# The first two weight granules taken by k-tiles, x split two granules ahead, identity transposes at the start, small loads later

### What does this kernel compute?

```python
D_MODEL, SEQ = 4096, 256
def hybrid_layer(x, w_in, conv_w, pos_k, w1_k, w2_k, pos_v, w1_v, w2_v, w_out, ln_g, ln_b):
    proj = jnp.einsum('btd,df->btf', x, w_in)
    (h, bg, cg, z_conv, q, k_cmp, v_cmp, k_slc, v_slc, k_win, v_win,
     z_att, gate_logits) = jnp.split(proj, split_at, axis=-1)
    y_conv = short_conv_mixer(h, bg, cg, conv_w) * jax.nn.silu(z_conv)
    y_att = nsa_mixer(q, k_cmp, v_cmp, k_slc, v_slc, k_win, v_win, gate_logits,
                      pos_k, w1_k, w2_k, pos_v, w1_v, w2_v) * jax.nn.silu(z_att)
    mixed = jnp.concatenate([y_conv, y_att], axis=-1)
    out = jnp.einsum('btf,fd->btd', mixed, w_out)
    return layer_norm(DEEPNORM_ALPHA * x + out, ln_g, ln_b)
```

### What does the change do?

- The first two granules are loaded as two halves of one k-tile each (256 KB), each half is split by itself, and TensorE takes them half by half: for a k-tile the products with x's high part, then those with its low part, then, after the first half, the transposes of the next piece of x.
- The order of the first loads is: first half of granule 0, x piece 0, second half, x piece 1, the two halves of granule 1, x piece 2, granule 2, x piece 3, and so on.
- The splitting engines take x's pieces 0 and 1 between the halves of granules 0 and 1, piece 2 behind granule 2, then granule 3, and from there piece i + 2 ahead of granule i + 3 (before: piece i + 1).
- TensorE makes 12 transposes of the identity into a bank that is not in use ahead of x's first transposes, and 4 behind them.
- GpSimd waits for the end of granule 1 before it issues its small loads.

```diff
 # SyncE
+            def load_halves(n):
+                for k, done in ((0, half_landed[n]), (1, landed[n])):
+                    sp.dma_start(raw[n][:, k * W:(k + 1) * W],
+                                 w_in[(n * GK + k) * P:(n * GK + k + 1) * P, C_KCMP:C_KCMP + W]
+                                 ).then_inc(done, 16)
+                    if n == 0 and k == 0:
+                        x_piece(0)
+                x_piece(n + 1)
...
-            for n in range(PRO):
+            for n in range(HALVES):
+                load_halves(n)
+            for n in range(HALVES, PRO):
                 if n >= RING:
                     sp.wait_ge(s_lo, n - AHEAD)
-                if n == 0:
-                    x_piece(0)
                 first_loads(n)
-                for q in range(1, XP):
-                    if q == n + XA or n == 0 and q < XA:
-                        x_piece(q)
+                if n + 1 < XP:
+                    x_piece(n + 1)
 # GpSimd
+            pool.wait_ge(s_used, HALVES)
             for i in range(2):
                 for a in range(P // DC):
                     pool.dma_start(pos_sb[a * DC:(a + 1) * DC, i],
 # ScalarE (VectorE likewise, with low parts)
-            x_high(0)
-            for n in range(AHEAD):
+            def split_half(n, k, ready, done):
+                cols = slice(k * W, (k + 1) * W)
+                act.wait_ge(ready, 16)
+                act.activation(w_hi[n][:, cols], raw[n][:, cols], ACT.Copy).then_inc(done, 1)
+
+            for n in range(HALVES):
+                split_half(n, 0, half_landed[n], half_hi)
+                x_high(n)
+                split_half(n, 1, landed[n], s_hi)
+            for n in range(HALVES, AHEAD):
                 split(n)
+                x_high(n)
             for i in range(PRO):
-                if i < XP - 1:
-                    x_high(i + 1)
+                if AHEAD <= i + HALVES < XP:
+                    x_high(i + HALVES)
...
 # TensorE
+            def first_granule(n):
+                for k, done in enumerate((half_lo, s_lo)):
+                    pe.wait_ge(done, n + 1)
+                    if k == 0:
+                        pe.wait_ge(xt_h, n + 1)
+                    wh, wl = w_hi[n][:, k * W:(k + 1) * W], w_lo[n][:, k * W:(k + 1) * W]
+                    for t in range(TT):
+                        xh = xt_hi[:, GK * n + k, t * P:(t + 1) * P]
+                        pe.matmul(bank[t][:, :], xh, wl, start=n == 0 and k == 0, stop=False)
+                        pe.matmul(bank[t][:, :], xh, wh, start=False, stop=False)
+                    if k == 0:
+                        pe.wait_ge(xt_l, n + 1)
+                    for t in range(TT):
+                        xl = xt_lo[:, GK * n + k, t * P:(t + 1) * P]
+                        mm = pe.matmul(bank[t][:, :], xl, wh, start=False, stop=False)
+                    if k == 0:
+                        x_transposes(n + 1)
+                mm.then_inc(s_used, 1)
+
             pe.wait_ge(s_const, 1)
+            for _ in range(WARM[0]):
+                transpose(bank[2][:, 0:P], ident[:, :])
             x_transposes(0)
+            for _ in range(WARM[1]):
+                transpose(bank[2][:, 0:P], ident[:, :])
+            for n in range(HALVES):
+                first_granule(n)
...
-            chunk_granules(0, 0, 0, xt_hi, xt_lo, 0, chunk0_steps)
+            chunk_granules(0, 0, 0, xt_hi, xt_lo, 0, chunk0_steps, HALVES)
```

More of the change, by code:

```diff
@@ L71 @@
 XP = GC
-XA = 2
+HALVES = 2
+WARM = (12, 4)
 XS = 8
@@ L268, in build @@
         landed = [sem(f"landed{i}") for i in range(RING)]
+        half_landed = [sem(f"half_landed{i}") for i in range(HALVES)]
+        half_hi, half_lo = sem("half_hi"), sem("half_lo")
         s_hi = sem("s_hi")
@@ L751, in _, with split_half @@
             dve.memset(as_f32(vc[:, :, :]), 0.0).then_inc(vc_0, 1)
-            x_low(0)
-            for n in range(AHEAD):
+            def split_half(n, k, high, done):
+                cols = slice(k * W, (k + 1) * W)
+                dve.wait_ge(high, n + 1)
+                low(w_lo[n][:, cols], raw[n][:, cols], w_hi[n][:, cols], done)
+            for n in range(HALVES):
+                split_half(n, 0, half_hi, half_lo)
+                x_low(n)
+                split_half(n, 1, s_hi, s_lo)
+            for n in range(HALVES, AHEAD):
                 split(n)
+                x_low(n)
             for i in range(PRO):
-                if i < XP - 1:
-                    x_low(i + 1)
+                if AHEAD <= i + HALVES < XP:
+                    x_low(i + HALVES)
                 if i == GC:
@@ L1115, in a_transposes, with chunk_granules @@
                     last.then_inc(a_ps, 1)
-            def chunk_granules(base, g, per, hi, lo, pair, steps):
-                for j in range(GC):
+            def chunk_granules(base, g, per, hi, lo, pair, steps, j0=0):
+                for j in range(j0, GC):
                     steps(j)
```

### What did one profiled run look like?

The page is one execution under the profiler, slowest core; times in us unless marked ns, Lnnn a source line. Parts: engine busy times, 40 slices in busy tenths (PEclk is TensorE's granted clock), DMA queues, the critical chain, the costliest instruction groups (busy, mean ns, idle before and its releaser), DMA issues.

```text
span 1758.3 us, 24157 instructions
## 1 busy us (share of the span) xinstructions
PE 1735.9 (99%) x7879; PEld 1441.2 (82%) x7879; DVE 1211.6 (69%) x1857; ACT 791.9 (45%) x958; POOL 74.7 (4%) x101
## 2 busy tenths in 40 slices
PE   7999999999999999999999999999999999999997
PEld 6888888888888888888888888888888888888885
DVE  5667657888665688866568887656788865555555
ACT  4455444444444444444445454444545343333343
POOL 2000000000000000000000000000000021111112
PEclk9999999999999999999999999999999999999998
DMA  8576766656676665667665656766656777666664
GB/s 288 173 228 197 195 195 178 193 167 192 191 197 192 180 180 180 180 189 208 193 195 174 181 178 182 212 195 190 181 168 187 239 226 215 205 207 205 204 190 146
DMA packets 236959, 341.71 MB, mean 194 GB/s; under 512 B 12060, under 2 KB 94348, under 8 KB 236716
## 3 DMA queue, kind: packets, MB, share of 16 engines
q1 hardware_dynamic: 234688, 333.49, 64.3%
q0 software_dynamic: 2160, 6.79, 1.1%
HBM read 336.04 MB, written 4.19 MB: 194 GB/s over the span
## 4 chain that ended last, share of the span: by engine, by line
PE 96%; DVE 2%; DMA 1%; issue 1%; ACT 0%; SPq 0%; POOL 0%; POOLq 0%; ACTq 0%; DVEq 0%
PE bank L1082 31%; PE bank L1084 31%; PE bank L1083 31%; DMA raw<-in_w_in 1%; PE bank L1089 0%; DVE parts L720 0%; PE bank L1252 0%; DVE q_t L809 0%; PE bank L1234 0%; PE bank L1232 0%; PE bank L1233 0%; ACT parts L560 0%; DVE a_t L710 0%; PE bank L1250 0%; PE bank L1248 0%
## 5 line engine op out<-in xcount | busy, mean ns | idle before, releaser
L720 DVE TENSOR_TENSOR parts<-raw,parts 128x1024 fp32r<-128x1024 f32 x616 | 762.4, 1244 | 482.1 <-ACT parts L560 477.5
L560 ACT ACTIVATE parts<-raw 128x1024 fp32r<-128x1024 f32 x616 | 649.5, 1060 | 811.7 <-PE bank L1084 768.1
L1082 PE MATMUL bank<-parts,xt_hi 128*128 128x512 f32 x1920 | 750.7, 391 | 2.0 <-DVE xt_lo L710 1.6
L1084 PE MATMUL bank<-parts,xt_lo 128*128 128x512 f32 x1920 | 748.3, 390 | 0.0
L1083 PE MATMUL bank<-parts,xt_hi 128*128 128x512 f32 x1920 | 748.2, 390 | 0.0
L1082 PEld LDWEIGHTS bank<-parts,xt_hi 128*128 128x128 f32 x1920 | 361.0, 188 | 76.9 <-DVE xt_lo L710 1.8
L1084 PEld LDWEIGHTS bank<-parts,xt_lo 128*128 128x128 f32 x1920 | 360.9, 188 | 75.5
L1083 PEld LDWEIGHTS bank<-parts,xt_hi 128*128 128x128 f32 x1920 | 361.1, 188 | 73.8
L1082 PE MATMUL bank<-parts,mix_hi 128*128 128x512 f32 x512 | 199.7, 390 | 0.0
L1083 PE MATMUL bank<-parts,mix_hi 128*128 128x512 f32 x512 | 199.2, 389 | 0.0
L1084 PE MATMUL bank<-parts,mix_lo 128*128 128x512 f32 x512 | 199.2, 389 | 0.0
(11 more groups left out here) (158 smaller groups left out, 666.0 us busy)
## 6 DMA issues: line engine op xcount, KB each, us to landing
raw<-in_w_in SPq DMA_DIRECT2D x420, 512.0 KB, 3.6
raw<-in_w_out SPq DMA_DIRECT2D x128, 512.0 KB, 4.4
raw<-in_w_in SPq DMA_DIRECT2D x128, 256.0 KB, 3.2
x_tok<-in_x SPq DMA_DIRECT2D x16, 256.0 KB, 6.4
x_res<-in_x POOLq DMA_DIRECT2D x8, 512.0 KB, 4.5
out_y<-y SPq DMA_DIRECT2D x16, 256.0 KB, 2.4
raw<-in_cmp_w_k SPq DMA_DIRECT2D x4, 512.0 KB, 4.8
raw<-in_cmp_w_v SPq DMA_DIRECT2D x4, 512.0 KB, 4.4
```

The costliest lines, as they stand in the source:

```text
L560: act.activation(w_hi[s][:, :], raw[s][:, :], ACT.Copy).then_inc(s_hi, 1)
L720: dve.tensor_tensor(w_lo[s][:, 0:width], raw[s][:, 0:width], as_f32(w_hi[s][:, 0:width]), ALU.subtract).then_inc(s_lo, 1)
L1082: pe.matmul(acc, xh, wl, start=first and k == 0, stop=False)
L1084: mm = pe.matmul(acc, xl, wh, start=False, stop=last and k == GK - 1)
```

### What were the times without the change?

| | |
|---|---|
| median of 3 runs | 1758.84 us |
| the profiled execution: its time, its span | 1759.97 us, 1758.3 us |
| TensorE busy | 1735.9 us (99% of the span) |
| VectorE busy, ScalarE busy | 1211.6 us (69%), 791.9 us (45%) |
| first of 40 slices: TensorE, TensorE's clock, DMA | 7 tenths, 9 (full), 8 tenths |
| granted clock, whole span | 0.997 |
| mean DMA traffic | 194 GB/s |

### What was expected?

The prediction took TensorE as the bound from granule 2 on, and granule 2 as bound by its load: 12 + 1.07 + 1.23 + 0.7 = 15.0 us against 19.7, a gain of 4.7 us. It forecast 1754.1 us, range 1751.8 to 1756.8.

### What happened to the run time?

New time over old: 0.9978, so close to no change.

| | before | after |
|---|---|---|
| median of 20 runs each | 1759.07 us (1757.24 to 1761.21) | 1755.01 us (1752.78 to 1757.77) |
| profiled execution: its time, its span | 1759.97 us, 1758.3 us | 1756.29 us, 1754.7 us |
| granule 2's first matmul | 19.70 us | 13.85 us |
| TensorE busy | 1735.9 us | 1738.4 us |

The ratio of the times is 0.9978 (95% interval 0.9971 to 0.9984): 4.06 us less, with an interval of about 2.8 to 5.1 us. That is faster by a little over 0.2% (0.16% to 0.29%).

The account below looks back on a forecast made before the run.

Parts of the forecast that it names:

- That only the start matters, as TensorE sets the time from granule 2 on: From granule 2 TensorE runs without gaps, so the change gains only what it brings forward that start, at 19.70 us.
- TensorE begins near 6.5 us with the loads by halves: At granule 0, loading by halves lets TensorE begin near 6.5 us rather than 9.
- The identity transposes give back up to 2.5 us: In granule 0, warm-up transposes from about 2 us cut 0.44 us per matmul towards 0.23, up to 2.5 us.
- Granule 2 is then bound by its own load, plus 3.0 us: Granule 2 starts at 15.0 us: landing at 12, then 1.07 and 1.23 for its split, 0.7 for x's piece 2.
- With that alone granule 1 could start near 13, about 3.5 us earlier: At granule 1, splitting x's piece 1 ahead of granule 2 alone allows a start near 13, about 3.5 us earlier.
- The small loads and x's moved piece bring the landing forward by 1 to 2 us: Moving about 0.4 MB and 0.25 MB from before the early loads lands granule 2 1 to 2 us earlier, near 12.
- Nearly all of it should last: After the start nearly all of 4.7 us stays: loads take 2.2 us, TensorE 3.2 us a granule, splits have slack.
- The way to the other side: First 16 granules: loads no earlier, weight splits held up, TensorE waits some 0.5 us on several; 1762 us; slower: 0.04.

Follow-up runs that it names:

- the second trace of before: The kernel before with only 12 identity transposes added in the wait for the values' compression sums, its start unedited: 1758.43 us, ratio 0.9996.

### Why was the prediction nearly right, and where it was off?

The main cause of the measured 4.06 us (1759.07 to 1755.01 us) is that TensorE no longer works one granule behind its data at the start. In both traces of the kernel before's start granule 2 begins 6.2 us after its own weights have landed; in the changed kernel, and in the variants that keep its split order and its warm-up transposes, it begins 2.97 to 2.98 us after. This gives 3.2 us, one granule with its transposes. Before, granule 1 could only start when granule 2's load, its split and the low part of x's next piece were done, because x's piece was split behind granule 2; now granules 0 and 1 are done by then. The rest is the landing itself. With the loads of before granule 2's weights were there at 11.17, 11.49, 12.54 and 13.52 us in four traces, 12.2 us in the mean; with those of the change at 10.87, 11.36 and 11.25 us or before, some 11.2 us. That would be 1.0 us, but so few and scattered landings don't show that the change brings it. Together it makes 4.2 us, against the 4.06 measured.

The 3.2 us take two things at once. With only the order of the splits changed the kernel took 1757.99 us against 1759.34 for the kernel before: x is then there in time, but granule 0's matmuls stand 0.43 us apart, and granule 2 starts 5.6 us after its weights. With the whole change but its transposes the kernel took 1756.28 us, and granule 2 started at 16.03 instead of 13.85 us. With order and transposes and the old loads it took 1756.16 us, against 1759.43 for the kernel before on that chip, with granule 2 again 2.97 us behind its weights: this pair alone gives 3.27 us by the medians. The transposes alone were not tried. With the slow clock the loads by halves count too, as granule 0 starts at 6.45 instead of 8.39 us. What they and the late small loads add beside the fast clock was not resolved: with the small loads back at the start the kernel took 1755.84 us, and granule 2's load 7.20 us, between 6.55 and 7.05 us for the two executions without them.

Point by point:

- That only the start matters, as TensorE sets the time from granule 2 on: right in direction. Span less granule 2's start is 1737.6 to 1738.6 us in all five traces in which the clock doesn't fall later.
- TensorE begins near 6.5 us with the loads by halves: right, granule 0 started at 6.51 us.
- The identity transposes give back up to 2.5 us: right. Without them granule 2 started 2.2 us later. Granule 0's matmuls of 512 columns stood 0.43 us apart (1.2 GHz) without them and 0.23 to 0.24 us with them (2.4 GHz; in one of the four traces with them the first two were still 0.57 and 0.43 us apart). The Trainium skill, page "TensorE: Matmul & The Clock Gate", section "What's actually happening", says that throttled is the state in which the engine starts and that activity releases it; by that rule, the traces agree, 0.43 us for the first matmuls in every start without the extra transposes.
- Granule 2 is then bound by its own load, plus 3.0 us: right in form (2.98 us measured). The size was off: a landing near 12 us was assumed, it came at 10.87 us, and granule 2 started at 13.85 instead of 15.0 us. The lead over the traced kernel before was 5.85, not 4.7 us.
- "With that alone granule 1 could start near 13, about 3.5 us earlier": this step failed. "That" is the new order of the splits. The step took the late landing of one trace (13.52 us) as the rule and left out granule 0: at the slow clock its last matmul stood at 13.95 us in that same trace, so granule 1 could not have started near 13. With the order alone granule 1 started at 13.88 us, but in the second trace of before, with an earlier landing, it started at 14.14 us without it, and the whole kernel gained 1.35 us.
- The small loads and x's moved piece bring the landing forward by 1 to 2 us: not shown. The means above differ by 1.0 us, but the same loads of before landed granule 2 at 11.17, 11.49, 12.54 and 13.52 us in four executions; no term of this size can be read from one of them. The Trainium skill, page "DMA: Bandwidth & Descriptors", section "Issuing engines are not separate DMA queues", says that transfers issued by different engines run on the same 16 DMA engines and interleave. The traces agree in so far as these engines are full from 5 us on (share 1.01 and 1.02), but what the small loads delay stayed within the scatter.
- "Nearly all of it should last": this step failed for the two traces. Of the 5.85 us of lead 3.6 us are left in the span. TensorE waited 2.38 us near 125 us, its granted clock fell to 0.50 (1.2 GHz) and came back near 132 us. With 12 transposes put into that wait the changed kernel took 1753.74 us, 1.27 us less, with the clock full. But the loss isn't peculiar to the change. A mean granted clock of 0.995 or less, which all three traces with this fall show, was read in 21 of 50 runs of the kernel before and in 8 of 20 of the changed one, and in none of 18 runs with the wait filled. With the same 12 transposes the kernel before took 1758.43 us, 1.0 us less; its time alone doesn't show it (ratio 0.9996, 0.9987 to 1.0005). The gain is 4.7 us by the medians with the wait filled in both, and 4.06 us with it filled in neither, a difference that the intervals don't resolve.
- The way to the other side (splits held up by taking x two granules ahead) didn't occur: in the first 120 us TensorE waited for a split of x or of weights only 0.23 us ahead of granule 0 and 0.26 us ahead of granule 2, both times for a split of x.

The time came out near the forecast, 1755.01 us for 1754.1, and part of that is luck. The forecast gain of 4.7 us was worked out against one trace of before, an execution with a late landing; the lead of 5.85 us that the traces then showed (3.2 us of distance, 2.65 us of landing) was too large for the same reason, and the fall of the clock, which wasn't in the sum, took some of it in the profiled execution of the changed kernel and not in that of before.

### What carries over to other kernels?

At the start of a kernel, ask for each engine how long after its data have landed it gets to them; here that distance carried the gain. It was 6.2 us, came to 5.6 us with the order of the splits alone, and to 3.0 us only when the speed of TensorE was mended too. Read transfer times at the start from more than one execution before a sum rests on them. After a wait of TensorE of about 2 us look at the granted clock behind it: with 12 free transposes in the wait none of 18 runs read a mean clock of 0.995 or less, and the medians were 1.27 and 1.0 us lower, though the intervals don't settle that gain.

### What did the runs show of the hardware?

- Landings at the start scatter widely. With the same program of loads granule 2's weights were there between 11.17 and 13.52 us after the start, 7.2 to 9.5 us after they were issued, with the DMA engines full (share 1.02 to 1.07 between 5 and 10 us).
- A wait alone doesn't say whether the clock falls. It fell behind waits of 1.81, 2.19 and 2.38 us and held behind waits of 1.69, 1.73 and 2.02 us, all behind the same work (the wait of 1.81 us was followed by another of 0.41 us). What decides was not found.
- A fall is dear beside its wait: after 2.38 us of waiting the clock stayed at 1.2 GHz for about 7 us, as it did after 2.19 us, and after 1.81 us for about 3.6 us. Span less granule 2's start was 1739.4 to 1741.6 us with a fall and 1737.6 to 1738.6 us without, 1 to 4 us more; up to 0.7 us of that is the longer wait itself.
- The fall seems common: the kernel before read a mean clock of 0.995 or less in 21 of 50 runs, the changed kernel in 8 of 20, and with the wait filled in both 0 of 18 did. Of 21 runs of the kernel before on one chip the 9 with such a clock had a median of 1760.36 us, the others of 1758.12 us.
- A mean clock over a kernel mixes its falls: one trace without a fall near 130 us read 0.996, as the clock also falls around the wait of 3.85 us near the end.
